# Moving the side work of a weight-streaming kernel from before to after each unit's weight split

## The edit

In the general walk of ScalarE and VectorE, side work was run at the head of each step (`early`) wherever a stage has any. After the change it is at the head in the stages xa_q and xa_o alone; in all others it is run at the end of the step, behind the epilogue, the split of unit j+4, and the rest of the epilogue before. TensorE's order and the DMA queue's order are unchanged, and no instruction is added or removed.

```diff
             else:
                 for i in rounds(eng, stage.iters, *counts):
-                    walk(stage, i, split, epilogues, side=side, early=bool(side))
+                    walk(stage, i, split, epilogues, side=side, early=stage.name in ("xa_q", "xa_o"))
```

## The computation

```python
# block 1 (layer 0): two streams, x (latent) and ctx, modulated by ada_params(c, ada_w, ada_b)
xm = x * (1 + scale) + shift
q, k, v, o, z_m, gates, u_p, z_p = split(xm @ w_in_even)
q, k = silu(dwconv3(q)), silu(dwconv3(k))
h = mlstm_scan(q, k, v, gates)          # both directions, state of ctx first
y = concat(normalize(h * sigmoid(o)) * g * silu(z_m), pool(u_p) @ pool_w * silu(z_p))
x = layer_norm(alpha * x + gate * (y @ w_out_even))
# block 1 (layer 1): spatial gating
u, v, z = split(xm @ w_in_odd); s = w_sp @ layer_norm(v) + b_sp
x = layer_norm(alpha * x + gate * ((u * s * silu(z)) @ w_out_odd))
# block 2
hn = rmsnorm(x); q, k, v, g_ret, xr, yr, g_a, g_b = split(hn @ w_in_2)
ret = head_groupnorm(retention(rotary(q), rotary(k), v))
hr = rg_lru(causal_dwconv4(xr))
merged = sigmoid(g_a) * ((silu(g_ret) * ret) @ w_proj_ret) + sigmoid(g_b) * ((gelu(yr) * hr) @ w_proj_rnn)
x = x + merged @ w_mix_out
x = x + cross_attention(rmsnorm(x), rmsnorm(mem)) @ w_o      # stages xa_q, xa_o; mem_k, mem_v run first
x = x + conv_gated_ffn(rmsnorm(x))
out = rmsnorm(x)
```

## Baseline

| what | before |
|---|---|
| time, median of 3 runs | 3314.46 us (3309.66 to 3315.11) |
| profiled execution: own time, span | 3314.46 us, 3312.7 us |
| TensorE matmul busy (weight loads) | 3129.2 us, 94% (2686.5 us, 81%) |
| VectorE busy | 2213.1 us, 67% |
| ScalarE busy | 1626.5 us, 49% |
| chain that ended last, by engine | PE 83%, DVE 9%, ACT 3% |
| DMA over the span | 199 GB/s read and written |

### Its profile

The page is one execution under the profiler, slowest core; times in us unless marked ns, Lnnn a source line. Parts: engine busy times, 40 slices in busy tenths (PEclk is TensorE's granted clock), DMA queues, the critical chain, the costliest instruction groups (busy, mean ns, idle before and its releaser), DMA issues.

```text
span 3312.7 us, 45891 instructions
## 1 busy us (share of the span) xinstructions
PE 3129.2 (94%) x16880; PEld 2686.5 (81%) x16880; DVE 2213.1 (67%) x2661; ACT 1626.5 (49%) x1886; POOL 55.6 (2%) x52
## 2 busy tenths in 40 slices
PE   7999899999979997899999989998998999999997
PEld 5878787788868886787888878887887888888886
DVE  6667877668867877755665875566546667766444
ACT  5555444245544455543454755444434565655432
POOL 0000330000000000000000000000000000000000
PEclk9999999999989998899999999999999999999998
DMA  7887667377736764454455445556444555555553
GB/s 275 315 316 250 228 217 258 119 269 283 269 127 237 281 225 146 146 190 134 160 196 195 173 157 186 182 189 213 139 141 144 186 196 187 183 194 190 186 186 123
DMA packets 179516, 662.04 MB, mean 200 GB/s; under 512 B 20004, under 2 KB 20388, under 8 KB 178216
## 3 DMA queue, kind: packets, MB, share of 16 engines
q1 hardware_dynamic: 177704, 655.89, 58.3%
q10 hardware_dynamic: 1664, 4.19, 0.3%
HBM read 653.71 MB, written 6.29 MB: 199 GB/s over the span
## 4 chain that ended last, share of the span: by engine, by line
PE 83%; DVE 9%; ACT 3%; DVEq 2%; issue 1%; DMA 1%; ACTq 0%; SPq 0%
PE acc L689 44%; PE acc L691 22%; PE acc L698 4%; PE acc L700 4%; PE acc L699 4%; DVE w_lo L1716 2%; ACT w_hi L1153 1%; DVE gate_ratio L2471 1%; PE msc L646 1%; PE msc L648 1%; DVE mod_raw L1727 1%; PE msc L797 0%; PE acc L849 0%; PE msc L1051 0%; PE msc L828 0%
## 5 line engine op out<-in xcount | busy, mean ns | idle before, releaser
L689 PE MATMUL acc<-a_pair,w_hi 128*128 128x512 f32 x4864 | 1722.4, 398 | 45.4 <-DVE w_lo L1716 14.7
L1716 DVE TENSOR_TENSOR w_lo<-raw,w_hi 128x1024 fp32r<-128x1024 f32 x1020 | 1242.6, 1226 | 716.9 <-ACT w_hi L1153 709.2
L1153 ACT CAST w_hi<-raw 128x1024 fp32r<-128x1024 f32 x1020 | 1063.1, 1050 | 918.1 <-PE acc L691 685.1
L691 PE MATMUL acc<-a_pair,w_lo 128*128 128x256 f32 x4864 | 1364.6, 281 | 0.0
L689 PEld LDWEIGHTS acc<-a_pair,w_hi 128*128 128x128 f32 x4864 | 918.3, 189 | 265.3 <-issue 34.4
L691 PEld LDWEIGHTS acc<-a_pair,w_lo 128*128 128x128 f32 x4864 | 923.7, 190 | 1.8
L689 PE MATMUL acc<-b_pair,w_hi 128*128 128x512 f32 x1280 | 449.2, 397 | 2.4 <-DVE b_pair L2544 2.4
L691 PE MATMUL acc<-b_pair,w_lo 128*128 128x256 f32 x1280 | 357.1, 279 | 0.0
L689 PEld LDWEIGHTS acc<-b_pair,w_hi 128*128 128x128 f32 x1280 | 241.0, 188 | 60.3 <-DVE b_pair L2544 2.8
L698 PE MATMUL acc<-w_hi,a_pair 128*128 128x512 f32 x640 | 255.0, 398 | 26.9 <-DVE w_lo L1716 15.8
L1184 ACT COPY halves_b<-acc 128x512 f32<-128x512 f32 x200 | 117.1, 586 | 316.0 <-PE acc L691 315.9
(11 more groups left out here) (319 smaller groups left out, 2002.5 us busy)
## 6 DMA issues: line engine op xcount, KB each, us to landing
raw<-in_w_ffn_up SPq DMA_DIRECT2D x176, 512.0 KB, 4.2
mod_raw<-in_w_mod SPq DMA_DIRECT2D x128, 512.0 KB, 5.1
raw<-in_w_ffn_down SPq DMA_DIRECT2D x88, 512.0 KB, 3.6
ada_raw<-in_w_ada SPq DMA_DIRECT2D x64, 512.0 KB, 5.7
raw<-in_w_xa_k SPq DMA_DIRECT2D x32, 512.0 KB, 4.7
raw<-in_w_xa_v SPq DMA_DIRECT2D x32, 512.0 KB, 4.7
raw<-in_w_k SPq DMA_DIRECT2D x32, 512.0 KB, 4.3
raw<-in_w_v SPq DMA_DIRECT2D x32, 512.0 KB, 4.9
```

Source lines behind the costliest of these rows:

```text
L689: pe.matmul(out, w_h[:, cols], pair[:, :, kc, :], start=begin, stop=False, skip_group_check=True)
L691: mm = pe.matmul(out[:, 0:T], w_l[:, cols], pair[:, 0, kc, :], start=False, stop=end, skip_group_check=True)
L1153: nc.scalar.copy(w_hi[:, slot], source).then_inc(hi_done, 1)
L1716: vec.tensor_tensor(w_lo[:, slot], source, w_hi[:, slot].bitcast(F32), ALU.subtract).then_inc(lo_done, 1)
```

## On the chip

New time over old: 1.0112, so slower.

| what | before | after |
|---|---|---|
| time, median of four executions | 3314.18 us (3309.66 to 3315.11) | 3350.27 us (3348.26 to 3351.12) |
| ratio, 95% interval | | 1.0112 (1.0096 to 1.0128) |
| profiled execution: own time, span | 3314.46, 3312.7 us | 3340.47, 3338.7 us |
| mean granted TensorE clock, profiled execution | 0.973 | 0.971 |
| TensorE matmul, VectorE, ScalarE busy | 3129.2, 2213.1, 1626.5 us | 3132.0, 2212.9, 1626.2 us |

A forecast was written before the change was run, and what follows sets the result against it. TensorE was taken as the limit, busy 94% of the span. Losses of 4 and 3.5 us less a gain of 5 us made about 3 us slower: 3317.5 us, range 3304 to 3333 us.

The forecast's parts named there:

- a loss of over 0.2%: Whole kernel: slower by over 0.2%, chance 0.34; within 0.2% had 0.44, faster by over 0.2% had 0.22.
- the new order is the old one with the side work one unit later: Moved stages: step by step the same order, side work one unit later, or each split one piece of side work earlier.
- the loss at the squares of mem: mem_k: first square stands behind unit 4's cast; landing about 2 us, cast 1.05 us and a similar square, about 4 us.
- The gain forecast from earlier splits: mem_v, ctx_v, lat_v, merge_a: bursts of lag cut by 1 to 2 us; merge_a's end backlog unchanged; 5 us taken.
- the waits for w_lo as 31 us in all: Whole kernel: TensorE's total wait for w_lo, 31 us; more split lead could bring back 12 us or so, near 3306 us.
- the sum of the losses: mem_k's squares 4 us, plus heads, scaled keys and gating about 3.5 us.
- the retention heads, the scaled keys and the gating: rnn_x, lat_k and probably sgu_u: side results TensorE already waits for come later, about 3.5 us in all.
- passes on: mem_k: VectorE's chain of norm and pairs carries the squares' 4 us to the pair starting the first weight unit.
- at least one split, 1.23 us: VectorE: least delay of each side result that TensorE already waits for, 1.23 us.

## Afterwards

### Why the prediction was wrong

**The main cause.** The time rose from 3314.18 to 3350.27 us because results of side work reach TensorE later. In the profiled executions TensorE's waits for such results grew by 30.0 us: 9.6 for the pairs (the high and low halves of the activations) of mem and ctx, 6.3 for the gates of the recurrence in merge_a, 3.3 for the squares of mem, 3.3 for the spatial gating, 2.9 for the columns that the first mLSTM scores need, 2.5 for the retention heads, 2.1 for the scaled keys. Other waits fell by 6.9 us, and the net 23.1 us are most of the 26.0 us between these two executions. That the order of the side work is what costs is shown by moving it stage by stage: late in mem_k alone it cost 0.60% (0.44 to 0.75%), late in mem_v to lat_q alone 0.19% (0.08 to 0.30%), late from lat_o on 0.56% (0.35 to 0.77%). That the waits carry the loss is read from the traces, and they do not hold all of it (see what stays open).

**What was right.** The direction, though only 3 us were forecast, called near what can be told apart, and a loss of over 0.2% was given a chance of 0.34; that TensorE is the limit and the other engines cost time only where it waits; that the new order is the old one with the side work one unit later; and the size of the loss at the squares of mem, which were to wait for the cast of weight unit 4. With these squares alone late TensorE's sums began 3.0 us later and its first weight unit 3.6 us later, where 4 were forecast (the landing, put at 2 us, took 1.2: the constants ended at 16.6 us and the cast of unit 4 began at 17.8 us); the time rose by 0.12% (-0.03 to 0.27%).

The gain forecast from earlier splits, 5 us, was met by luck. The waits for w_lo, the low half of a weight unit that a split makes, fell by 4.7 us, and the wait for the convolved keys by 2.2. (The forecast took the waits for w_lo as 31 us in all; with the 8.7 us of the modulation units they were 40.) But it did not come from having more lead everywhere: with only the mod_sums (VectorE's modulation products) moved behind the splits the two waits for w_lo were 16.8 and 16.1 us beside 15.8 and 15.5, and the time did not fall. Most of it, 3.2 us, came in merge_a, which the forecast had left out for having too much work on VectorE: with side work late there alone the waits for w_lo in this stage fell from 11.4 to 8.1 us, and 6.4 us of waiting for the gates came in their place.

**The step that failed.** It is the sum of the losses: 7.5 us were forecast and 30.0 came, for two reasons.

First, the list was too short. The forecast counted the squares, the retention heads, the scaled keys and the gating; these grew by 11.2 us. It said that VectorE's chain "passes on" the 4 us of mem_k's squares, and put nothing on the pairs that end this chain, which come one step later themselves. There the largest loss lay: with all of mem_k's side work but the squares late, TensorE's wait for the pairs rose from 10.1 to 17.2 us and the time by 0.24% (0.10 to 0.38%). The gates of the recurrence and the columns, 9.2 us more, were not on the list either. The columns are held up by a mod_sum, which no matmul needs at that point: with the mod_sums alone moved TensorE's wait for the columns was 11.3 us in place of 8.0.

Second, the price of one item, "at least one split, 1.23 us", was too low: the heads, the keys and the gating cost 2.5, 2.1 and 3.3 us. A split does not only take VectorE's 1.23 us. It waits until TensorE has used the unit whose slot it overwrites, and then for ScalarE's cast of 1.05 us; side work behind it inherits both waits. In mem_k this closes a loop: TensorE's second weight unit needs a pair that now stands behind two splits, the first of which waits for TensorE's first weight unit to end. In the trace the chain from that end through cast, w_lo, side step, w_lo and pair takes 5.7 us, and TensorE, which has two other units to do in between, stands for the last 3.6 us of it (1.2 us before the change). The forecast's own sentence, that the side work comes one unit later, had the right size (TensorE's time for a unit); the sum used the split's time in its place. In rnn_x it is an epilogue that comes between: two pieces of the normalisation, in place of one, were left behind a convolution, with a split between them, and the wait grew by 2.5 us.

**The clock.** After some of the new waits TensorE works at the lower of its two levels. Around the gating's wait in sgu_u, the row of the kernel after and that of the kernel before (stretch, busy us of TensorE's matmuls and weight loads, VectorE, ScalarE, GpSimd, granted clock, DMA share, GB/s):

```profile
1052.00:1072.00 20.00, 15.83 (x88) 13.96 (x87) 14.37 (x24) 6.30 (x8) 0.00 (x0) 0.91 0.52 173
```

```profile
1035.00:1055.00 20.00, 19.13 (x122) 16.97 (x121) 19.49 (x31) 5.85 (x8) 0.00 (x0) 1.00 0.75 258
```

The granted clock was 1.00 in this stretch and is 0.91: it fell to 0.50 behind the wait (1060.5 to 1062.5 us), TensorE's 16 transposes there took 3.53 us in place of 2.05, and the wait of 3.3 us more became a lag of 4.8 us. The Trainium skill, "TensorE: Matmul & The Clock Gate", Part 1: The HAM clock gate, says that the array runs at half its rate after it has been idle and at the full rate only after activity; the trace agrees, with a fall behind a wait of 4.2 us that is not there behind one of 0.9 us. So a new wait can cost more than its length.

**What stays open.** The profiled executions are 26.0 us apart, the medians 36. The profiled execution of the kernel after was the fastest of its six, 3340.47 us at a mean granted clock of 0.971; the other five took 3348 to 3352 us at 0.967 to 0.969. A lower clock fits the further 10 us (an estimate: 0.002 to 0.004 of 3340 us are 7 to 13 us), but no trace of such an execution exists, so where it fell is not shown. Nor is the clock all that differs between executions: with side work late in mem_k alone the profiled one took 3320.66 us and the other five 3329 to 3338 us, at the same mean granted clock (0.971 to 0.972). There the medians are 17 us apart and the traces show 6.2 us; what the rest is stays open.

### What to carry to other kernels

When an engine feeds a ring and produces side results in one fixed order, price a move of side work by everything that the work then stands behind, waits included: a refill that overwrites a slot waits for the consumer itself, so a consumer that needs the side result soon waits for its own progress. List every place where the limiting engine waits for a result of the moved work, from its waits view, add what now comes behind moved work that it does not need, and follow each chain back to the next wait on that engine before adding up. Do not count on lead for the ring: with only the mod_sums behind the splits the waits for w_lo did not fall, and in merge_a, where VectorE was busy for 81 of 90 us, 3.3 us less of them were traded for 6.4 us of waiting for the gates.

### What the runs showed of the hardware

At the full granted clock TensorE ran at two paces that differ by 1.9%. The same part of ffn_up, which the change does not touch, in the kernel before and in the one with side work late from lat_o on, 350 us each (stretch, busy us of TensorE's matmuls and weight loads, VectorE, ScalarE, GpSimd, granted clock, DMA share, GB/s):

```profile
2650.00:3000.00 350.00, 350.00 (x2021) 308.62 (x2020) 243.65 (x295) 213.06 (x256) 0.00 (x0) 1.00 0.58 190
```

```profile
2660.00:3010.00 350.00, 350.00 (x1983) 303.47 (x1982) 239.32 (x292) 207.17 (x248) 0.00 (x0) 1.00 0.59 188
```

2021 matmuls in one, 1983 in the other, both at 1.00 and without a wait; between 2700 and 2800 us the lag of the second grows from 8.8 to 10.7 us. Both kernels of a pair can be the slower one: from 3000 us to the end the kernel before, set beside the kernel with the whole change, loses 4.5 us in this way. That is most of what the lag between the waits is made of; why the pace changes is not shown. The executions of the kernel before spread from 3302 to 3325 us, so effects of 0.1% were not to be had from the times here and had to be read from the waits.
